# Out-projections with one 512-column matmul for the high weights, and two VectorE adds per tile

## The chip, the core and the metric

The kernel runs on one core of a Trainium2 chip. It is given one launch, and the metric is the device time of that launch in microseconds (us). TensorE (PE in the profile; its weight loads are PEld) does the matmuls, VectorE (DVE), ScalarE (ACT) and GpSimd (POOL) the elementwise work, and SyncE (SP) starts the weight transfers. Matmul results land in PSUM, 8 banks of 128 partitions by 512 float32 columns; everything else lives in SBUF.

## What is computed

A two-layer encoder trunk on 256 frames of width 1024, in float32. Each layer adds four things to a residual stream `x`; the change touches the second, the projection `@ w_out` of the 16 heads back to width 1024:

```
for i in range(DEPTH):                                  # DEPTH = 2
    x = x + 0.5 * swiglu(rmsnorm(x, ln_ffn1[i]), w_ffn1_gu[i], w_ffn1_down[i])
    h = rmsnorm(x, ln_mix[i])
    x = x + mixer(h)      # concatenate(heads of two kinds) @ w_out, w_out 1024 x 1024
    x = x + 0.5 * swiglu(rmsnorm(x, ln_ffn2[i]), w_ffn2_gu[i], w_ffn2_down[i])
    gate = jax.nn.sigmoid(rmsnorm(x, ln_ple[i]) @ w_ple_gate[i])
    x = x + gate * (p[i] @ w_ple_proj[i])
return rmsnorm(x, ln_final)
```

Layer 0 mixes with forgetting attention and stick-breaking attention, layer 1 with chunked attention and sliding-window attention.

## The kernel before

**Numbers in two parts.** TensorE multiplies in a short float format (fp32r). To keep float32 accuracy every operand is split into a high part and a low part, and a product is high weights by high activations, high weights by low activations and low weights by high activations. The residual stream lies transposed in `xT` (128 features by 8 blocks by 256 frames). `osp` holds the heads' output, with both parts side by side: for each of 8 blocks of features 256 columns high and then 256 columns low. The scaled stream for the next product is `xsA`, in the same form.

**Weights.** A ring of four slots takes chunks of 1 MB. SP loads a chunk to `raw`. ScalarE copies it, half a chunk at a time, to the high part in `wsp` (L511), VectorE subtracts that from `raw` and so makes the low part (L746), and TensorE then reads both. `advance` puts these half chunks ("units") between the other work of ScalarE and VectorE, at places written out by hand. ScalarE may overwrite a slot of `wsp` only when the tiles that read it are done.

**Two forms of product.** `product` issues three matmuls of 256 columns for one block of 128 features (L1063 to L1065), all into columns 0 to 255 of the bank. `wide_product` issues two (L1072, L1073): high weights by both activation parts, 512 columns into the whole bank, and low weights by the high part, 256 columns into the upper half of it. A reader of such a bank must add the two halves. The gate-up and down products of the feed-forward stages use `wide_product`, and `down` adds the halves to the residual on VectorE in two instructions, by way of the tile `tile_s` (L869, L872). The projections in and out of the mixers use `product`.

**The out-projection** (`mixer_out`, one function per engine). Its 8 output tiles `m` are each made in two halves of four feature blocks, since the heads of the second kind are not done when the first half starts. First half: for each `m`, TensorE does a step of the attention that still runs, with the tile put between its parts (`attention_step` with `out_half` as its `tile`), and VectorE does its part of that step and adds the tile to `xT` (L987). Second half: TensorE runs the 8 tiles one after the other, with a transpose of the layer's embedding `pin` (L1360) after the sixth; VectorE adds each tile to `xT` (L992), computes the low part of the block before (`low_part`, L810) and splits units for the chunks that come next. ScalarE, in `new_stream`, waits for each block of `xT`, writes its high part (L571) and its square (L574), and copies the next unit (L511). The tiles rotate over three PSUM banks; TensorE waits for the VectorE add that frees a bank. The next stage is the gate-up of the second feed-forward; its first tile takes the 8 blocks of `xsA` in order and waits for the low part of each.

**The attention beside the first half.** In layer 1, a head takes: TensorE scores, VectorE logits with the bias and the row's maximum (L951), ScalarE exponentials (L651, L656), VectorE sum, reciprocal and scaling (L965 to L970), TensorE transposes (L1273), ScalarE copy (L670), TensorE product with the values (L1302, L1306), and ScalarE and VectorE write it to `osp` (L680, L979). In layer 0's second group VectorE has two instructions in a head (L954, L975), ScalarE an exponential, a logarithm and the exponential L676.

All engines run their instructions in the order written; semaphores order the engines among themselves.

Of the kernel before, what the change touches and what calls it, by code (L numbers as in the profile page):

```python
# [5 lines left out]
ALU = mybir.AluOpType  # L6
# [7 lines left out]
P = 128  # L14
D_MODEL, SEQ, D_FF, D_PLE, DEPTH = 1024, 256, 2816, 256, 2
# [5 lines left out]
KD = D_MODEL // P  # L21
# [5 lines left out]
RING = 4  # L27
# [95 lines left out]
def trunk(nc, x, p, ln_ffn1, w_ffn1_gu, w_ffn1_down, ln_mix, w_in_even, b_forget, w_out_even, w_in_odd,  # L123
# [14 lines left out]
    with ExitStack() as ctx:  # L138
        def sb(name, shape, dt):
            return ctx.enter_context(nc.sbuf_tensor(name, shape, dt))  # L140

        def sem(name):
            return ctx.enter_context(nc.semaphore(name))


        xT = sb("xT", [P, KD, SEQ], F32)
# [7 lines left out]
        with ExitStack() as region:  # L154
            osp = region.enter_context(nc.sbuf_tensor("osp", [P, KD, 2, SEQ], F32R))
# [40 lines left out]
        tile_s = sb("tile_s", [P, SEQ], F32)  # L196
# [22 lines left out]
        ps = ctx.enter_context(nc.psum_tensor("ps", [P, 8, 512], F32))  # L219
# [15 lines left out]
        resid, xs_hi, xs_lo = sem("resid"), sem("xs_hi"), sem("xs_lo")  # L235
# [6 lines left out]
        half_resid, tile_half = sem("half_resid"), sem("tile_half")  # L242
# [73 lines left out]
        def out_slots(layer, m):  # L316

            i = len(IN_TILES[layer]) - FIRST_SLOT[layer] + m
            return (i,) if i < SLOTS else ()

        def out_bank(layer, u):
            return (len(IN_TILES[layer]) - 8 + u) % 3
# [414 lines left out]
        def _(dve):  # L737
            ptr = [0]

            def split_unit(u, ph, lap=0):  # L740

                c, half = u // 2, u % 2
                s, n = c % RING, ph.unit
                sl = slice(half * n, (half + 1) * n)
                dve.wait_ge(hi, u + 1 + 2 * RING * lap)
                dve.tensor_tensor(wsp[:, s, 1, sl], raw[:, s, sl], wsp[:, s, 0, sl].bitcast(F32), ALU.subtract).then_inc(lo, 1)  # L746

            def phase_of(u):
                return [ph for ph in phases if ph.c0 <= u // 2][-1]

            def advance(to):
                while ptr[0] < min(to, 2 * n_chunks):
                    split_unit(ptr[0], phase_of(ptr[0]))
                    ptr[0] += 1

            state = {"T": 0, "n": 0, "o": 0, "h": 0}
# [41 lines left out]
            def next_tile():  # L798

                state["T"] += 1  # L800
                dve.wait_ge(tile_done, state["T"])

            def low_part(norm, m):
                R = KD * norm + m
                if norm == 8:
                    return
                dve.wait_ge(xs_hi, R + 1)
                xs = stream(norm)
                dve.wait_ge(resid, R + 1)
                dve.scalar_tensor_tensor(xs[:, m, 1, :], xT[:, m], gain(norm, m), xs[:, m, 0, :].bitcast(F32),  # L810
                                         ALU.mult, ALU.subtract).then_inc(xs_lo, 1)
# [112 lines left out]
            def attention_step(layer, i, units):  # L924
# [51 lines left out]
                if 3 <= i and (g - 3) % 2 == 1:  # L976
# [2 lines left out]
                    dve.tensor_tensor(osp[:, pair % KD, 1, :], ps[:, BANK_O[pair % 2], 0:SEQ], osp[:, pair % KD, 0, :].bitcast(F32),  # L979
                                      ALU.subtract).then_inc(os_lo, 1)  # L980

            def mixer_out(ph, norm):
                for m in range(KD):
                    for i in out_slots(ph.layer, m):
                        attention_step(ph.layer, i, 2 * (ph.c0 + RING) - (m == 0))
                    next_tile()
                    dve.tensor_tensor(xT[:, m], ps[:, out_bank(ph.layer, m), 0:SEQ], xT[:, m], ALU.add).then_inc(half_resid, 1)  # L987
                    advance(2 * (ph.c0 + RING))
                for m in range(KD):
                    next_tile()  # L990
                    dve.wait_ge(half_resid, KD * ph.layer + m + 1)
                    dve.tensor_tensor(xT[:, m], ps[:, out_bank(ph.layer, KD + m), 0:SEQ], xT[:, m], ALU.add).then_inc(resid, 1)  # L992
                    if m:
                        low_part(norm, m - 1)
                    advance(2 * (ph.c0 + RING) + m // 2)
                low_part(norm, KD - 1)
                advance(2 * (ph.c0 + RING + 2))
                dve.wait_ge(p_hi, ph.layer + 1)
                dve.tensor_tensor(psp[:, :, 1, :], ps[:, 5, :].rearrange("p (k t) -> p k t", k=KPLE),
                                  psp[:, :, 0, :].bitcast(F32), ALU.subtract).then_inc(p_lo, 1)  # L1000
# [25 lines left out]
            norm = 1  # L1026
# [22 lines left out]
        def _(pe):  # L1049
# [3 lines left out]
            def reuse(bank):  # L1053
                if bank in reader:
                    pe.wait_ge(*reader[bank])

            def product(bank, weights, moving, first, last, ready=None):

                whi, wlo = weights
                if ready is not None:  # L1060
                    pe.wait_ge(*ready)
                out_ = ps[:, bank, 0:SEQ]
                pe.matmul(out_, whi, moving[:, 0, :], start=first, stop=False)  # L1063
                pe.matmul(out_, whi, moving[:, 1, :], start=False, stop=False)  # L1064
                return pe.matmul(out_, wlo, moving[:, 0, :], start=False, stop=last)  # L1065

            def wide_product(bank, weights, moving, first, last, ready=None):

                whi, wlo = weights
                if ready is not None:  # L1070
                    pe.wait_ge(*ready)
                pe.matmul(ps[:, bank, :], whi, moving.rearrange("p s t -> p (s t)"), start=first, stop=False)  # L1072
                return pe.matmul(ps[:, bank, SEQ:], wlo, moving[:, 0, :], start=False, stop=last)  # L1073

            def chunk_w(slot, k, col, width=256):
                base = k * width + col
                return wsp[:, slot, 0, base:base + P], wsp[:, slot, 1, base:base + P]
# [27 lines left out]
            def chunk_ready(c, lap=0):  # L1105
                pe.wait_ge(lo, 2 * c + 2 + 2 * RING * lap)
# [228 lines left out]
            def out_half(ph, m, half, norm):  # L1335

                bank, c = out_bank(ph.layer, KD * half + m), ph.c0 + m // 2
                chunk_ready(c)
                reuse(bank)
                for k in range(KD // 2):  # L1340
                    f = KD // 2 * half + k
                    ready = (os_lo, KD * ph.layer + f + 1) if m == 0 else None
                    mm = product(bank, chunk_w(c % RING, f, (m % 2) * P), osp[:, f], k == 0, k == KD // 2 - 1, ready)
                mm.then_inc(tile_done, 1)
                reader[bank] = (half_resid, KD * ph.layer + m + 1) if half == 0 else (resid, KD * (norm + 1) + m + 1)

# [42 lines left out]
            for m in range(KD):  # L1389
                if m >= 4:  # L1390
                    pe.wait_ge(resid, m - 3)
                for t in range(TOK):
                    mm = pe.transpose(ps[:, m % 4, t * P:(t + 1) * P], xin[:, t, m * P:(m + 1) * P], ident[:])
# [3 lines left out]
            norm = 0  # L1397
# [51 lines left out]
```

## Time and profile before

| what | value |
|---|---|
| three runs | 1095.34, 1106.65 and 1098.8 us, median 1098.8 us |
| the profiled execution | 1100.13 us, of which 1097.3 us lie between its first and its last instruction |
| busy in the span | PE 1056.0 us (96%), PEld 939.4 (86%), DVE 773.1 (70%), ACT 590.3 (54%), POOL 82.7 (8%) |
| out-projection, layer 0, with the attention beside it | 309.00 to 334.90 us: PE busy 23.11 of 25.90 us, DVE 11.49, ACT 10.63 |
| second half of it, layer 0 | 334.90 to 348.00 us: PE busy 13.10 of 13.10 us, DVE 8.57, ACT 7.19 |
| out-projection, layer 1, with the attention beside it | 831.00 to 852.90 us: PE busy 18.77 of 21.90 us, DVE 14.91, ACT 12.06 |
| second half of it, layer 1 | 852.90 to 865.00 us: PE busy 12.10 of 12.10 us, DVE 8.24, ACT 7.24 |

A row of a timeline gives the start in us from the span's start, the duration in us, the engine, the line of the kernel, the operation, the tile that it writes and those that it reads, the shape, and how many such instructions follow each other. In square brackets stands how long the engine was idle just before, and which instruction of which engine ended that. An instruction may start before the one in front of it on its engine has ended: matmuls, weight loads and VectorE's instructions overlap in part, so what an instruction takes from its engine is read from one start to the next.

### The profile page before, as it was taken

Reading aid. Unit: us, or ns where it says so; the run is one execution under the profiler, and the core shown is the slowest. Engines: PE = TensorE matmul, PEld = TensorE weight load, DVE = VectorE, ACT = ScalarE, POOL = GpSimd, SP = SyncE. Lnnn points to the kernel's source line nnn. Section 1 sums busy time; section 2 is a strip of 40 time slices with the busy share of each in tenths; the row PEclk is TensorE's granted clock in tenths of the full one; section 3 lists DMA queues with packets and bytes.
Section 4 is the critical chain, followed back from the end, with each engine's and each line's share of the span. In section 5 each row is a group of like instructions: output and inputs, shape, how many; then the busy total and the mean of one; then the engine's idle time right before and its main releaser. Section 6 shows DMA issues by size and latency. Waiting matters only on the chain. (4 is left out here: it accounts for less than half of the span.)

```text
span 1097.3 us, 18523 instructions
## 1 busy us (share of the span) xinstructions
PE 1056.0 (96%) x6691; PEld 939.4 (86%) x6691; DVE 773.1 (70%) x1361; ACT 590.3 (54%) x1027; POOL 82.7 (8%) x112
## 2 busy tenths in 40 slices
PE   4999999999989999999999999999998999999996
PEld 3888888999879888888888888888986888888886
DVE  5877766576656887865688878656767697776566
ACT  4565545534555665644565656445466665654553
POOL 4000001000002000001020000002203200000102
PEclk9999999999999999999999999999899999999998
DMA  7655446763422756447646564577633276544731
GB/s 248 216 190 191 143 137 180 230 192 120 134 93 76 229 187 207 125 141 210 216 154 209 190 206 126 146 203 223 209 105 115 87 235 198 180 137 141 219 116 39
DMA packets 225847, 183.93 MB, mean 168 GB/s; under 512 B 4648, under 2 KB 224512, under 8 KB 225792
## 3 DMA queue, kind: packets, MB, share of 16 engines
q1 hardware_dynamic: 222688, 181.45, 52.9%
q10 hardware_dynamic: 3104, 1.77, 0.6%
q8 instruction: 31, 0.51, 0.2%
q14 instruction: 24, 0.20, 0.1%
HBM read 182.02 MB, written 1.06 MB: 167 GB/s over the span
## 5 line engine op out<-in xcount | busy, mean ns | idle before, releaser
L746 DVE TENSOR_TENSOR wsp<-raw,wsp 128x1024 fp32r<-128x1024 f32 (+1 forms) x382 | 423.4, 1125 | 68.8 <-ACT wsp L511 62.1
L1072 PE MATMUL ps<-xsA,wsp 128*128 128x512 f32 x1056 | 374.9, 399 | 4.4 <-DVE wsp L746 3.9
L511 ACT ACTIVATE wsp<-raw 128x1024 fp32r<-128x1024 f32 (+1 forms) x382 | 355.7, 958 | 31.3 <-PE ps L1065 29.1
L1073 PE MATMUL ps<-xsA,wsp 128*128 128x256 f32 x1056 | 297.3, 282 | 0.0
L1072 PE MATMUL ps<-hff,wsp 128*128 128x512 f32 x704 | 246.6, 395 | 0.0
L1072 PEld LDWEIGHTS ps<-xsA,wsp 128*128 128x128 f32 x1056 | 199.2, 189 | 54.0 <-issue 5.2
L1073 PEld LDWEIGHTS ps<-xsA,wsp 128*128 128x128 f32 x1056 | 200.7, 190 | 0.0
L1073 PE MATMUL ps<-hff,wsp 128*128 128x256 f32 x704 | 197.4, 280 | 0.0
L1072 PEld LDWEIGHTS ps<-hff,wsp 128*128 128x128 f32 x704 | 132.0, 187 | 31.0
L1073 PEld LDWEIGHTS ps<-hff,wsp 128*128 128x128 f32 x704 | 133.0, 189 | 0.0
L1072 PE MATMUL ps<-xsB,wsp 128*128 128x512 f32 x352 | 124.3, 396 | 2.3 <-DVE xsB L810 2.1
L761 DVE TENSOR_TENSOR sq<-ps,sq 128x512 f32<-128x512 f32 x88 | 60.5, 687 | 88.2 <-ACT sq L527 88.2
L571 ACT ACTIVATE xsA<-xT,gains 128x256 fp32r<-128x256 f32 x56 | 28.4, 507 | 153.9 <-DVE xT L872 128.1
L527 ACT ACTIVATE sq<-ps 128x512 f32<-128x512 f32 x88 | 51.8, 588 | 108.8 <-PE ps L1073 108.8
L1063 PE MATMUL ps<-xsA,wsp 128*128 128x256 f32 x360 | 106.4, 296 | 3.5 <-DVE wsp L746 3.5
L1064 PE MATMUL ps<-xsA,wsp 128*128 128x256 f32 x360 | 103.6, 288 | 0.0
L1065 PE MATMUL ps<-xsA,wsp 128*128 128x256 f32 x360 | 103.6, 288 | 0.0
L1073 PE MATMUL ps<-xsB,wsp 128*128 128x256 f32 x352 | 99.3, 282 | 0.0
L530 ACT ACTIVATE silu<-gate_n 128x256 f32<-128x256 f32 x88 | 36.8, 418 | 84.8 <-DVE gate_n L763 84.8
L1072 PEld LDWEIGHTS ps<-xsB,wsp 128*128 128x128 f32 x352 | 66.6, 189 | 17.7 <-DVE xsB L810 2.6
L1063 PEld LDWEIGHTS ps<-xsA,wsp 128*128 128x128 f32 x360 | 71.0, 197 | 5.1 <-DVE wsp L746 3.7
L1064 PEld LDWEIGHTS ps<-xsA,wsp 128*128 128x128 f32 x360 | 71.0, 197 | 0.1
(172 smaller groups left out, 1284.9 us busy)
## 6 DMA issues: line engine op xcount, KB each, us to landing
raw<-in_w_ffn_gu_dram SPq DMA_DIRECT2D x88, 1024.0 KB, 5.1
raw<-in_w_ffn_down_dram SPq DMA_DIRECT2D x64, 704.0 KB, 4.7
raw<-in_w_in_even_dram SPq DMA_DIRECT2D x12, 1024.0 KB, 5.6
raw<-in_w_in_odd_dram SPq DMA_DIRECT2D x9, 1024.0 KB, 6.4
raw<-in_w_ple_gate_dram SPq DMA_DIRECT2D x8, 1024.0 KB, 5.9
raw<-in_w_out_even_dram SPq DMA_DIRECT2D x4, 1024.0 KB, 5.2
raw<-in_w_out_odd_dram SPq DMA_DIRECT2D x4, 1024.0 KB, 5.6
raw<-in_w_ple_proj_dram SPq DMA_DIRECT2D x2, 1024.0 KB, 4.9
```

The costliest lines, as they stand in the source:

```text
L511: act.activation(wsp[:, s, 0, half * n:(half + 1) * n], raw[:, s, half * n:(half + 1) * n], ACT.Copy).then_inc(hi, 1)
L527: act.activation(cross[:], ps[:, b:b + 3:2, SEQ:], ACT.Copy).then_inc(gu_cross, 1)
L530: act.activation(silu[:], gate_n[:, 0], ACT.Silu).then_inc(gu_silu, 1)
L571: act.activation(stream(norm)[:, m, 0, :], xT[:, m], ACT.Copy, scale=gain(norm, m)).then_inc(xs_hi, 1)
L746: dve.tensor_tensor(wsp[:, s, 1, sl], raw[:, s, sl], wsp[:, s, 0, sl].bitcast(F32), ALU.subtract).then_inc(lo, 1)
L761: dve.tensor_tensor(cross[:], ps[:, b:b + 3:2, 0:SEQ], cross[:], ALU.add).then_inc(gu_sum, 1)
L1063: pe.matmul(out_, whi, moving[:, 0, :], start=first, stop=False)
L1064: pe.matmul(out_, whi, moving[:, 1, :], start=False, stop=False)
L1065: return pe.matmul(out_, wlo, moving[:, 0, :], start=False, stop=last)
L1072: pe.matmul(ps[:, bank, :], whi, moving.rearrange("p s t -> p (s t)"), start=first, stop=False)
L1073: return pe.matmul(ps[:, bank, SEQ:], wlo, moving[:, 0, :], start=False, stop=last)
```

## The change

TensorE: `out_half` calls `wide_product` in place of `product`. A tile of four feature blocks is then 4 matmuls of 512 columns and 4 of 256, where it was 12 of 256; its result lies in the bank's two halves. VectorE: a helper `add_tile` adds one half of the bank to `xT` and leaves the sum in `tile_s`, waits for that, and adds the other half and writes `xT`. It replaces the single adds in both halves of the stage. `tile_s` is one tile, so every use but the first of a half also waits for the add before.

```diff
+            def add_tile(m, bank, done):
+                if m:
+                    dve.wait_ge(*done)
+                dve.tensor_tensor(tile_s[:], ps[:, bank, 0:SEQ], xT[:, m], ALU.add).then_inc(tile_half, 1)
+                state["h"] += 1
+                dve.wait_ge(tile_half, state["h"])
+                return dve.tensor_tensor(xT[:, m], ps[:, bank, SEQ:], tile_s[:], ALU.add)
+
             def mixer_out(ph, norm):
                 for m in range(KD):
                     for i in out_slots(ph.layer, m):
                         attention_step(ph.layer, i, 2 * (ph.c0 + RING) - (m == 0))
                     next_tile()
-                    dve.tensor_tensor(xT[:, m], ps[:, out_bank(ph.layer, m), 0:SEQ], xT[:, m], ALU.add).then_inc(half_resid, 1)
+                    add_tile(m, out_bank(ph.layer, m), (half_resid, KD * ph.layer + m)).then_inc(half_resid, 1)
                     advance(2 * (ph.c0 + RING))
+                dve.wait_ge(half_resid, KD * (ph.layer + 1))
                 for m in range(KD):
                     next_tile()
-                    dve.wait_ge(half_resid, KD * ph.layer + m + 1)
-                    dve.tensor_tensor(xT[:, m], ps[:, out_bank(ph.layer, KD + m), 0:SEQ], xT[:, m], ALU.add).then_inc(resid, 1)
+                    add_tile(m, out_bank(ph.layer, KD + m), (resid, KD * norm + m)).then_inc(resid, 1)
                     if m:
                         low_part(norm, m - 1)
                     advance(2 * (ph.c0 + RING) + m // 2)
...
-                    mm = product(bank, chunk_w(c % RING, f, (m % 2) * P), osp[:, f], k == 0, k == KD // 2 - 1, ready)
+                    mm = wide_product(bank, chunk_w(c % RING, f, (m % 2) * P), osp[:, f], k == 0, k == KD // 2 - 1, ready)
```

How VectorE's order moves, at two places. First, layer 1, first half: the fourth add of the stage (`m` = 3), between the write of a pair of heads to `osp` and the logits of the next head. Before:

```order
L970 TENSOR_SCALAR probs<-probs,rinv 128x256
L979 TENSOR_TENSOR osp<-ps,osp 128x256
L987 TENSOR_TENSOR xT<-ps,xT 128x256
L951 ISA probs,negmax<-ps,bias_swa,nsink 128x128
L951 ISA negmax 128x1
```

And now:

```order
L970 TENSOR_SCALAR probs<-probs,rinv 128x256
L979 TENSOR_TENSOR osp<-ps,osp 128x256
L986 TENSOR_TENSOR tile_s<-ps,xT 128x256
L989 TENSOR_TENSOR xT<-ps,tile_s 128x256
L951 ISA probs,negmax<-ps,bias_swa,nsink 128x128
L951 ISA negmax 128x1
```

A second add stands ahead of the next head's logits. Second, layer 0, second half, the tiles `m` = 5 and 6 with the unit behind them and the last tile's add; what each instruction waits for stands in brackets. Before:

```order
L992 TENSOR_TENSOR xT<-ps,xT 128x256 [waits half_resid,tile_done]
L810 SCALAR_TENSOR_TENSOR xsA<-xT,gains,xsA 128x256 [waits resid,xs_hi]
L992 TENSOR_TENSOR xT<-ps,xT 128x256 [waits half_resid,tile_done]
L810 SCALAR_TENSOR_TENSOR xsA<-xT,gains,xsA 128x256 [waits resid,xs_hi]
L746 TENSOR_TENSOR wsp<-raw,wsp 128x1024 [waits hi]
L992 TENSOR_TENSOR xT<-ps,xT 128x256 [waits half_resid,tile_done]
```

And now:

```order
L986 TENSOR_TENSOR tile_s<-ps,xT 128x256 [waits resid,tile_done]
L989 TENSOR_TENSOR xT<-ps,tile_s 128x256 [waits tile_half]
L810 SCALAR_TENSOR_TENSOR xsA<-xT,gains,xsA 128x256 [waits resid,xs_hi]
L986 TENSOR_TENSOR tile_s<-ps,xT 128x256 [waits resid,tile_done]
L989 TENSOR_TENSOR xT<-ps,tile_s 128x256 [waits tile_half]
L810 SCALAR_TENSOR_TENSOR xsA<-xT,gains,xsA 128x256 [waits resid,xs_hi]
L746 TENSOR_TENSOR wsp<-raw,wsp 128x1024 [waits hi]
L986 TENSOR_TENSOR tile_s<-ps,xT 128x256 [waits resid,tile_done]
L989 TENSOR_TENSOR xT<-ps,tile_s 128x256 [waits tile_half]
```

`resid` is raised by L989 alone, so ScalarE and the low part of a block start behind the second add; each single add ahead of and behind the unit is now a pair.

## Rows read from the trace of the kernel before

**Rows 1.** The page's first part: busy time, share of the span, instructions.

```profile
PE 1056.0 (96%) x6691; PEld 939.4 (86%) x6691; DVE 773.1 (70%) x1361; ACT 590.3 (54%) x1027; POOL 82.7 (8%) x112
```

**Rows 2.** Timeline of PE, a tile of the out-projection: start, duration, engine, line, operation.

```profile
339.28 0.28 PE L1063 MATMUL ps<-osp,wsp 128*128 128x256 f32 x1
...
340.72 0.28 PE L1063 MATMUL ps<-osp,wsp 128*128 128x256 f32 x1
```

**Rows 3.** Timeline of PE, wide products of two gate-up stages.

```profile
39.78 0.40 PE L1072 MATMUL ps<-xsA,wsp 128*128 128x512 f32 x1
...
42.25 0.40 PE L1072 MATMUL ps<-xsA,wsp 128*128 128x512 f32 x1
...
355.05 0.39 PE L1072 MATMUL ps<-xsA,wsp 128*128 128x512 f32 x1
...
357.47 0.40 PE L1072 MATMUL ps<-xsA,wsp 128*128 128x512 f32 x1
```

**Rows 4.** Timeline of DVE, the two adds of a tile of the down stage.

```profile
202.16 0.42 DVE L869 SCALAR_TENSOR_TENSOR tile_s<-ps,xT 128x256 f32<-128x256 f32 x1 [1.62 <-PE ps L1073]
202.62 0.43 DVE L872 SCALAR_TENSOR_TENSOR xT<-ps,tile_s 128x256 f32<-128x256 f32 x1
```

**Rows 5.** Timeline of PE, out-projection of layer 0, first half: one of its waits.

```profile
314.53 0.22 PE L1239 MATMUL ps<-mask_sb,identb 128*128 128x128 bf16 x1 [0.67 <-ACT probsT L676]
```

**Rows 6.** Timeline of DVE, out-projection of layer 1, first half.

```profile
834.66 0.41 DVE L987 TENSOR_TENSOR xT<-ps,xT 128x256 f32<-128x256 f32 x1
835.05 1.23 DVE L746 TENSOR_TENSOR wsp<-raw,wsp 128x1024 fp32r<-128x1024 f32 x1
...
841.35 0.16 DVE L965 TENSOR_TENSOR rowsum<-rowsum,sinkexp 128x2 f32<-128x2 f32 x1 [1.08 <-ACT sinkexp L656]
...
842.21 0.42 DVE L987 TENSOR_TENSOR xT<-ps,xT 128x256 f32<-128x256 f32 x1
842.54 0.35 DVE L951 CUSTOM_DVE_ANT_0 probs<-ps,bias_swa,nsink 128x128 f32<-128x128 f32 x1
...
850.18 0.42 DVE L979 TENSOR_TENSOR osp<-ps,osp 128x256 fp32r<-128x256 f32 x1 [1.16 <-ACT osp L680]
```

**Rows 7.** Timeline of PE over the same stretch, two of its waits.

```profile
831.74 0.39 PE L1063 MATMUL ps<-osp,wsp 128*128 128x256 f32 x1 [2.00 <-DVE osp L979]
...
838.99 0.55 PE L1273 MATMUL ps<-ident,probs 128*128 128x128 f32 x3 [1.25 <-DVE probs L970]
```

**Rows 8.** Timeline of DVE, out-projection of layer 0, second half.

```profile
342.62 0.41 DVE L992 TENSOR_TENSOR xT<-ps,xT 128x256 f32<-128x256 f32 x1
...
346.07 0.42 DVE L992 TENSOR_TENSOR xT<-ps,xT 128x256 f32<-128x256 f32 x1
...
348.38 1.23 DVE L746 TENSOR_TENSOR wsp<-raw,wsp 128x1024 fp32r<-128x1024 f32 x1 [0.62 <-ACT wsp L511]
349.52 0.42 DVE L992 TENSOR_TENSOR xT<-ps,xT 128x256 f32<-128x256 f32 x1
```

**Rows 9.** Timeline of ACT over the same stretch.

```profile
346.58 0.51 ACT L571 ACTIVATE xsA<-xT,gains 128x256 fp32r<-128x256 f32 x1 [0.98 <-DVE xT L992]
...
347.31 1.04 ACT L511 ACTIVATE wsp<-raw 128x1024 fp32r<-128x1024 f32 x1
```

**Rows 10.** Timeline of PE, the first gate-up tile behind it: blocks 6 and 7.

```profile
350.55 0.50 PE L1072 MATMUL ps<-xsA,wsp 128*128 128x512 f32 x1 [0.27 <-DVE xsA L810]
...
351.12 0.50 PE L1072 MATMUL ps<-xsA,wsp 128*128 128x512 f32 x1
```

**Rows 11.** Busy time by stretch: length, PE, PEld, DVE, ACT, POOL (instructions), clock, DMA share, GB/s.

```profile
566.00:570.00 4.00, 1.92 (x10) 1.20 (x8) 3.35 (x8) 2.81 (x7) 1.58 (x2) 1.00 0.08 24
570.00:572.00 2.00, 2.00 (x11) 1.65 (x10) 1.86 (x6) 2.00 (x4) 0.14 (x1) 0.74 0.00 0
572.00:574.00 2.00, 2.00 (x8) 1.71 (x7) 1.69 (x11) 0.92 (x1) 0.00 (x0) 0.50 0.70 209
831.00:851.00 20.00, 16.87 (x137) 13.90 (x139) 14.22 (x55) 11.68 (x41) 4.57 (x4) 1.00 0.33 106
```

## The prediction

> **What bounds the kernel now.** I read the page's busy times first: TensorE is busy 96% of the span, VectorE 70% [rows 1]. Over the whole kernel this says that only TensorE's time counts and that VectorE has room. But that is a mean over stages, so I read the timelines of TensorE, VectorE and ScalarE in the two out-projections, which the change touches, and looked at each of TensorE's waits for what had ended last before it.
>
> There are four stretches. In layer 0's first half TensorE waits for ScalarE's exponential [rows 5]; four such waits, and the exponential waits for TensorE's own work, so the loop runs through TensorE and ScalarE, with VectorE aside. In layer 1's first half TensorE waits for VectorE: for `osp`, and for the scaled probabilities [rows 7]. There the loop of a head is VectorE logits, ScalarE exponentials, VectorE scaling. VectorE waits 1.08 us for ScalarE in each head and then goes from one instruction to the next; the add of the out-projection is one of these, and the next head's logits start 0.33 us behind the start of the add [rows 6]. So an add that looks like filler stands in the loop that TensorE waits for.
>
> In both second halves TensorE has no gap, but the work behind it is slower. Every second tile's add starts 3.45 us after the last such add [rows 8], where TensorE makes two tiles in 2.88 us (twice the 1.44 us of rows 2). The loop is: the add at 346.07 (tile 5), ScalarE's high part of that block at 346.58, square, copy of the next unit at 347.31, VectorE's low part of that unit at 348.38, the add of tile 7 at 349.52 [rows 8, 9]. So VectorE falls behind; the first gate-up tile takes what it left, and waits for the low parts of blocks 6 and 7 [rows 10]. That is where the end of the stage is set.
>
> **What the change does, part by part.**
>
> *TensorE.* A tile before: 12 matmuls in 1.44 us, 0.360 us for a block of features [rows 2]. The wide form on `osp` is not in the trace of before; the nearest are the wide products of gate-up, with the same shapes and other activations: 7 blocks in 2.47 us (0.353) and in 2.42 us (0.346) [rows 3]. The columns are the same 768, so only the third instruction's own cost is saved: 0.007 to 0.014 us a block, I take 0.0105. There are 128 blocks (2 layers, 16 half tiles, 4 blocks): 0.9 to 1.8 us in all. Only those count that lie where TensorE sets the pace: in layer 0 the first half's 8 tiles and about 3 of the second half before VectorE falls behind, in layer 1 about 5 tiles between the last wait and that point. 16 tiles by 4 by 0.0105 is 0.67 us (0 at the least, if the wide form on `osp` saves nothing; 0.9 us at most).
>
> *VectorE, 32 adds more.* Their price depends on whether the second may follow at once. An instruction that waits for nothing starts 0.33 us behind an add [rows 6]. The second add here waits for the first, as in the down stage, where the same pair starts 0.46 us apart [rows 4]. These are the bounds; I take 0.46, since that is the same wait on the same tile with the same shape. The added wait for the add before is over when its turn comes, and the one ahead of the second half as well, so I cost them at nothing; where two tiles' adds follow directly it could cost a further 0.13 us, at no place that is waited for.
>
> The Trainium skill (VectorE: DVE Perf Modes, section "The DRAIN you can't avoid") says that a semaphore after each operation costs nothing extra over a chain without. By that the second add would cost the 0.33 us of an add that nothing waits for, and the sum below would be 4.0 instead of 5.5 us. The rows of the pair say 0.46, and I go by them.
>
> Where the 32 added instructions lie:
>
> - Layer 0, first half, 8 adds: not in the loop. VectorE's exponent inputs are ready before ScalarE's exponential is due, and TensorE waits for that exponential. Cost 0, covered by VectorE's idle time; without that cover each would cost 0.46.
> - Layer 1, first half: the adds of tiles 0 to 3 stand ahead of the logits of the next head. Behind the waiting second add are queued the logits (L951); for these ScalarE's exponentials wait, and for those VectorE's scaling and TensorE's transposes. Once, a unit stands between, and it started 0.39 us behind the add instead of 0.33: 0.06 us of cover [rows 6]. So 4 by 0.46 less 0.06, 1.78 us. The adds of tiles 4 to 7 have no logits behind them, and VectorE was idle 1.16 us before the next `osp` write [rows 6]: cost 0.
> - Second halves: ScalarE starts a block only after the second add. In the loop, tile 5's second add delays ScalarE by 0.46, so the unit, so tile 7. Tile 6's second add falls where VectorE waited 0.62 us for ScalarE [rows 8] and fits. So each turn of the loop is 0.46 longer, 3.91 us in place of 3.45. The tiles on the path are 1, 3, 5 and 7: 4 by 0.46 is 1.84 us in each layer, 3.68 in both.
>
> What is late next: the low parts of blocks 6 and 7 and so the first gate-up tile's last blocks. TensorE has been busy without a wait from there, and all that follows (the column sums, the reciprocal root, the next units) hangs on that tile or on the same adds, so I find nothing that gives the time back.
>
> *Sum.* 1.78 + 3.68 = 5.46, less 0.67 of TensorE: 4.8 us more. The profiled execution took 1100.13 us, so 1104.9; on the median of the runs, 1098.8, it is 1103.6. I give 1104.
>
> **The rivals.**
>
> *Hidden.* VectorE is idle 30% of the span and all added adds lie in that, so only TensorE's saving remains, up to 1.8 us: 1100.1 - 1.3 = 1098.8. For it: the first half of layer 0, where they do hide. Against it: in rows 6 the logits follow the add with no idle time, and in rows 8 and 9 ScalarE starts right behind the add.
>
> *Wide is much faster.* A 512-column matmul takes no longer than one of 256, so that a block falls from 0.36 to 0.24 us: 64 blocks on the path by 0.12 is 7.7 us, less the 5.5 of VectorE, 2.2 faster: 1097.9. Against it: the wide products in rows 3 take 0.353 and 0.346 with the same two matmuls. The Trainium skill (TensorE: Matmul & The Clock Gate, "Back-to-back issue gap") gives a sustained 131 ns for a 512-column matmul in a stream with weight loads; by that a block would take 0.25 us, an estimate from 0.131 and the 0.12 of a 256-column matmul. The rows disagree.
>
> *VectorE saturates.* In a turn of the second halves' loop VectorE has 0.62 us left [rows 8], of which I spend 0.46. It decides from a pair that costs over 0.62 us more than the single add, since two pairs share a turn: at 0.75, say, a turn grows by 1.5 - 0.62, 0.88 us in place of 0.46, and six turns (three in each layer) by 2.5 us: 1106.5. For it: the margin is 0.16 us. Against it: the same pair takes 0.46 in rows 4.
>
> *Slower: TensorE's clock falls.* Between 566 and 570 us TensorE was busy 1.92 of 4 us, and the granted clock then fell to 0.50, the lower of its two levels (1.2 GHz of 2.4) [rows 11]. In layer 1's first half TensorE has the same kind of gaps, one of 2.00 us [rows 7], and the clock stayed at 1.00 [rows 11]. The change lengthens three of these by 0.4 us each. If the clock fell there and stayed low over that stretch, its 16.87 us of work would take up to 33.7 of what was 20 us: 13.7 us more, 1100.1 + 4.8 + 13.7 = 1118.6. It decides only if a gap becomes longer than the 2.00 us that left the clock alone; the longest one that grows is 1.25 us, to about 1.7. A short fall as at 570 would cost under 2 us and is in the range.
>
> **How the numbers follow.** The forecast 0.60, hidden 0.14, saturated 0.14, wide much faster 0.03, the clock 0.06, anything else 0.03. The forecast's own range is 1101 (0.33 for an add, 4.0 - 0.06, and 1.4 of TensorE's saving, on the median) to 1106 (nothing saved, on the profiled time). The range reaches to hidden and saturated, and since the three runs of before lie 1095 to 1107, a little beyond: 1097 to 1110. It leaves out the clock and the tails, under 0.2. A change of 1%, 11 us, is about what a measurement here can tell from none. Only the clock and a bad draw reach that upward (0.08), and next to nothing downward (0.02).
>
> **What would show it.** Right: 128 matmuls of 512 columns from `osp`, a block in 0.346 to 0.353 us; VectorE's pairs 0.46 us apart; in layer 1 the heads' logits about 0.46 us further from one another than before; in the second halves 3.9 us from tile 5's first add to tile 7's; a wait of TensorE of about 1.5 us in the first gate-up tile of each layer, in place of the 0.27 us of rows 10. The prediction falls if that wait stays small, if the logits keep their distance, if a block of `osp` takes 0.3 us or less, or if the granted clock falls in either stretch.

## The result and the profile after

The changed kernel takes 1106.8 us (median of 20 runs, 1098.9 to 1114.4), the kernel before 1098.9 us (median of 20 runs, 1094.7 to 1106.9). The ratio of the mean times is 1.0061, 95% interval 1.0036 to 1.0085: 6.7 us slower, 4.0 to 9.3 (the two medians lie 7.9 us apart, within that interval). Forecast were 1104.0 us, 4.8 us slower on the profiled time, in a range of 1097 to 1110. So the time lies in the range and the sign is right; 2 us are missing from the sum.

The page's first part, busy time as in [rows 1]: 128 matmuls fewer, 32 VectorE instructions more, and TensorE and VectorE busy 4.1 and 14.5 us longer.

```profile
PE 1060.1 (96%) x6563; PEld 934.4 (84%) x6563; DVE 787.6 (71%) x1393; ACT 590.4 (53%) x1027; POOL 83.4 (8%) x112
```

The lines have moved: the two adds are L986 and L989, `wide_product` L1081 and L1082, the column sums L1101. Timeline of TensorE, layer 1, `osp` as a wide product (start, duration, engine, line, operation), to hold against [rows 2]:

```profile
860.35 0.39 PE L1081 MATMUL ps<-osp,wsp 128*128 128x512 f32 x1
...
863.18 0.40 PE L1081 MATMUL ps<-osp,wsp 128*128 128x512 f32 x1
```

These are 8 blocks apart: 2.83 us, 0.354 a block, against 0.360 before. Timeline of VectorE, layer 1, first half, the counterpart of [rows 6]:

```profile
846.31 0.41 DVE L986 TENSOR_TENSOR tile_s<-ps,xT 128x256 f32<-128x256 f32 x1
846.76 0.42 DVE L989 TENSOR_TENSOR xT<-ps,tile_s 128x256 f32<-128x256 f32 x1
847.10 0.34 DVE L951 CUSTOM_DVE_ANT_0 probs<-ps,bias_swa,nsink 128x128 f32<-128x128 f32 x1
...
848.93 0.16 DVE L965 TENSOR_TENSOR rowsum<-rowsum,sinkexp 128x2 f32<-128x2 f32 x1 [1.08 <-ACT sinkexp L656]
...
850.58 0.34 DVE L951 CUSTOM_DVE_ANT_0 probs<-ps,bias_swa,nsink 128x128 f32<-128x128 f32 x1
...
858.66 0.42 DVE L979 TENSOR_TENSOR osp<-ps,osp 128x256 fp32r<-128x256 f32 x1 [0.69 <-ACT osp L680]
859.00 0.41 DVE L986 TENSOR_TENSOR tile_s<-ps,xT 128x256 f32<-128x256 f32 x1
859.45 0.42 DVE L989 TENSOR_TENSOR xT<-ps,tile_s 128x256 f32<-128x256 f32 x1
859.98 0.42 DVE L986 TENSOR_TENSOR tile_s<-ps,xT 128x256 f32<-128x256 f32 x1
...
860.78 0.41 DVE L979 TENSOR_TENSOR osp<-ps,osp 128x256 fp32r<-128x256 f32 x1
```

The pair starts 0.45 us apart, and the logits follow 0.34 behind the second add. The wait for ScalarE is 1.08 as before: the loop is the same, and longer by the second add. At the end VectorE waits 0.69 us where it waited 1.16, and the last `osp` write, at 860.78, waits no more. The same rows of before, two heads' logits and the last `osp` write:

```profile
836.19 0.34 DVE L951 CUSTOM_DVE_ANT_0 probs<-ps,bias_swa,nsink 128x128 f32<-128x128 f32 x1
...
839.51 0.34 DVE L951 CUSTOM_DVE_ANT_0 probs<-ps,bias_swa,nsink 128x128 f32<-128x128 f32 x1
...
852.10 0.42 DVE L979 TENSOR_TENSOR osp<-ps,osp 128x256 fp32r<-128x256 f32 x1 [0.82 <-ACT osp L680]
```

The logits after these, at 842.54 [rows 6], are 3.03 us behind those at 839.51; the same two are 3.48 us apart now.

Timeline of VectorE, layer 0, second half, the counterpart of [rows 8]:

```profile
345.62 0.41 DVE L986 TENSOR_TENSOR tile_s<-ps,xT 128x256 f32<-128x256 f32 x1
346.06 0.42 DVE L989 TENSOR_TENSOR xT<-ps,tile_s 128x256 f32<-128x256 f32 x1
...
347.59 0.89 DVE L810 SCALAR_TENSOR_TENSOR xsA<-xT,gains,xsA 128x256 fp32r<-128x256 f32 x1
348.40 1.21 DVE L746 TENSOR_TENSOR wsp<-raw,wsp 128x1024 fp32r<-128x1024 f32 x1
349.54 0.41 DVE L986 TENSOR_TENSOR tile_s<-ps,xT 128x256 f32<-128x256 f32 x1
```

and of ScalarE, the copy of that unit, the counterpart of [rows 9]:

```profile
347.30 1.04 ACT L511 ACTIVATE wsp<-raw 128x1024 fp32r<-128x1024 f32 x1
```

From tile 5's first add to tile 7's are 3.92 us, where it was 3.45. The unit (L746) no longer waits for ScalarE; it waited 0.62 before. ScalarE's copy still ends just ahead of it, at 348.34, so the loop through ScalarE is the one of before, and longer by the second add.

Timeline of TensorE, the waits of the first gate-up tile of layer 0 (first two rows) and of layer 1 (the rest), the counterpart of [rows 10]:

```profile
347.77 0.47 PE L1081 MATMUL ps<-xsA,wsp 128*128 128x512 f32 x1 [1.19 <-issue]
...
350.86 0.50 PE L1081 MATMUL ps<-xsA,wsp 128*128 128x512 f32 x1 [0.73 <-DVE xsA L810]
...
877.61 0.50 PE L1081 MATMUL ps<-xsA,wsp 128*128 128x512 f32 x1 [1.71 <-DVE xsA L810]
...
878.34 0.50 PE L1081 MATMUL ps<-xsA,wsp 128*128 128x512 f32 x1
...
878.94 0.61 PE L1101 MATMUL ps<-cumtri,sqsum 128*128 128x1 f32 x4
```

In layer 0 the lateness is paid in two pieces, the first of them at the tile's start; in layer 1 in one piece of 1.71 us, in front of block 6. What the clock did around that wait, and in layer 1's first half, stands in the busy time by stretch (length, PE, PEld, DVE, ACT, POOL, granted clock, DMA share, GB/s), the counterpart of [rows 11]:

```profile
838.00:840.00 2.00, 1.81 (x11) 1.22 (x13) 2.00 (x7) 1.44 (x7) 1.11 (x1) 0.77 0.97 336
840.00:842.00 2.00, 2.00 (x14) 1.14 (x10) 1.86 (x6) 1.30 (x2) 0.97 (x1) 0.50 0.49 168
...
876.00:878.00 2.00, 0.39 (x2) 0.30 (x2) 1.72 (x5) 0.74 (x3) 0.95 (x1) 1.00 0.54 185
878.00:880.00 2.00, 1.89 (x11) 1.32 (x10) 1.23 (x2) 2.00 (x4) 0.73 (x1) 1.00 0.03 8
880.00:882.00 2.00, 2.00 (x9) 1.66 (x8) 1.79 (x9) 2.00 (x3) 0.00 (x0) 0.51 0.18 37
```

The granted clock falls to 0.50 (1.2 of 2.4 GHz) twice: near 839 us and behind the 1.71 us wait, at 880. The profile of before has neither fall: its clock was 1.00 from 831 to 851 [rows 11], and around the first gate-up tile of layer 1:

```profile
866.00:876.00 10.00, 9.73 (x57) 8.00 (x56) 6.82 (x23) 7.08 (x11) 1.81 (x2) 1.00 0.52 170
```

### The profile page after: what moved, and what is told of

The parts are those of the page before. It is cut to its first block and busy times, and to the rows that moved or that the text cites. A ratio compares the mean times of both kernels' runs of the same rounds, so it can differ in the third digit from the quotient of the medians.

```text
span 1105.8 us, 18313 instructions
## 1 busy us (share of the span) xinstructions
PE 1060.1 (96%) x6563; PEld 934.4 (84%) x6563; DVE 787.6 (71%) x1393; ACT 590.4 (53%) x1027; POOL 83.4 (8%) x112
## 3 DMA queue, kind: packets, MB, share of 16 engines
q10 hardware_dynamic: 3104, 1.77, 0.6%
## 5 line engine op out<-in xcount | busy, mean ns | idle before, releaser
L746 DVE TENSOR_TENSOR wsp<-raw,wsp 128x1024 fp32r<-128x1024 f32 (+1 forms) x382 | 423.9, 1126 | 66.6 <-ACT wsp L511 60.1
L1081 PE MATMUL ps<-xsA,wsp 128*128 128x512 f32 x1056 | 376.4, 401 | 7.9 <-DVE wsp L746 4.1
L1082 PE MATMUL ps<-xsA,wsp 128*128 128x256 f32 x1056 | 296.9, 281 | 0.0
L1081 PEld LDWEIGHTS ps<-xsA,wsp 128*128 128x128 f32 x1056 | 200.2, 190 | 59.2 <-issue 7.0
L1081 PE MATMUL ps<-hff,wsp 128*128 128x512 f32 x704 | 246.6, 395 | 0.0
L1082 PEld LDWEIGHTS ps<-xsA,wsp 128*128 128x128 f32 x1056 | 200.8, 190 | 0.0
L1082 PE MATMUL ps<-hff,wsp 128*128 128x256 f32 x704 | 196.9, 280 | 0.0
L1081 PEld LDWEIGHTS ps<-hff,wsp 128*128 128x128 f32 x704 | 132.1, 188 | 31.4
L1082 PEld LDWEIGHTS ps<-hff,wsp 128*128 128x128 f32 x704 | 132.8, 189 | 0.0
L1081 PE MATMUL ps<-xsB,wsp 128*128 128x512 f32 x352 | 125.4, 399 | 2.3 <-DVE xsB L810 2.1
L1082 PE MATMUL ps<-xsB,wsp 128*128 128x256 f32 x352 | 99.7, 283 | 0.0
L1081 PEld LDWEIGHTS ps<-xsB,wsp 128*128 128x128 f32 x352 | 67.2, 191 | 17.8 <-DVE xsB L810 2.6
```

## How the stages are compared

The whole span is a poor yardstick for some 5 us: the feed-forward stages, which the change does not touch, can differ by over 3 us each from one execution to the next (last section). So each kernel's profile is compared with that of before stage by stage, by starts on VectorE: layer 0's out-projection from the fifth `osp` write to the low part of block 7; layer 1's first half from its third `osp` write to its last; its second half from there to the low part of block 7; and the first gate-up tile behind it from there to the write of `rstd`. In us more than before; "other" is layer 0's first gate-up tile:

```
                       layer 0  layer 1 1st  layer 1 2nd  gate-up L1  other   sum
after                   +1.63      +2.24        +1.58       +1.57      0.00  +7.02
after, again            +1.64      +1.95        +1.60       +2.79      0.00  +7.98
wide, one add           -0.24      -0.04        -0.05       +0.10      0.00  -0.23
narrow, two adds        +1.85      +2.53        +1.69       +1.64     +0.10  +7.81
first half only         -0.15      +2.01        -0.24        0.00      0.00  +1.62
second half only        +1.81       0.00        +1.84       +1.63     +0.09  +5.37
wide, rearranged        +0.50      -1.55        +0.45        0.00      0.00  -0.60
narrow, rearranged      -1.15      -2.00        -1.14       +0.13     +0.13  -4.03
the same, again         -1.12      -2.01        -1.13       +0.13     +0.11  -4.02
units only              +0.49      +1.96        +0.44       +0.10      0.00  +2.99
late adds only          +1.63      -1.53        +1.59       +2.84     +0.10  +4.63
```

After's 7.02 agrees with the 6.7 us that the runs show.

## The experiments

**Which part costs: the wide matmuls or the second add?** My theory was that the second add costs what it adds to VectorE's loops and that the wide form gives next to nothing; the rival was that the wide form itself matters, or that VectorE's adds are hidden. The first kernel has the wide matmuls and a single add; the add takes columns 0 to 255 of the bank, and the upper half, with the two products that have a low part, is left out of the result.

```diff
-                    mm = product(bank, chunk_w(c % RING, f, (m % 2) * P), osp[:, f], k == 0, k == KD // 2 - 1, ready)
+                    mm = wide_product(bank, chunk_w(c % RING, f, (m % 2) * P), osp[:, f], k == 0, k == KD // 2 - 1, ready)
```

> TensorE's part of the change alone: the wide products in both out-projections, and one VectorE add per tile as before. That add takes the lower half of the bank only, so the two products with a low part are left out of the result. Theory A (the second add in VectorE's loops costs the time): 0.7 to 1.8 us faster than before, that is a ratio of 0.998 to 0.999; the second halves' turn stays at 3.45 us from tile 5's add to tile 7's, the heads' logits in layer 1 keep their distances, and TensorE's wait in the first gate-up tile stays at 0.2 to 0.4 us. Theory B (the wide product itself costs the time, by its bank of 512 columns or its longer tail before the add may start): 3 to 7 us slower than before, with the second halves' turn above 3.7 us. Theory C (chance of the clock alone): the same as before within 2 us in either direction, and falls of the clock at the out-projections as in the changed kernel.

Measured: ratio 0.9991 (0.9966 to 1.0016), 1.0 us faster with an interval that holds zero; the stages give 0.23 us, less than the 0.7 expected at the least. The second kernel keeps the narrow matmuls of before and has two adds, the second with the bank multiplied by zero, so that the result stays.

```diff
-                    mm = wide_product(bank, chunk_w(c % RING, f, (m % 2) * P), osp[:, f], k == 0, k == KD // 2 - 1, ready)
+                    mm = product(bank, chunk_w(c % RING, f, (m % 2) * P), osp[:, f], k == 0, k == KD // 2 - 1, ready)
...
-                return dve.tensor_tensor(xT[:, m], ps[:, bank, SEQ:], tile_s[:], ALU.add)
+                return dve.scalar_tensor_tensor(xT[:, m], ps[:, bank, 0:SEQ], 0.0, tile_s[:], ALU.mult, ALU.add)
```

> VectorE's part alone: the three 256-column products as before, and two VectorE instructions per tile by way of tile_s (the second adds zero times the bank to it, so nothing is left out). Theory A: 5.5 us slower than before (ratio 1.004 to 1.007), more than the changed kernel by the 0.7 us of TensorE: the stretch of heads in layer 1 is 1.8 us longer, each second half 1.8 us; pairs 0.46 us apart; turn 3.9 us. Theory B: the same as before, within 1.5 us. Theory C: the same as before within 2 us.

Measured: ratio 1.0067 (1.0040 to 1.0094), 7.4 us slower, with pairs 0.44 to 0.46 us apart as in the changed kernel. That is above the 5.5 us expected, which left the clock out: 1.64 us stand in the gate-up column, behind a fall of the clock. The second add alone makes the whole loss; the wide form gives back between 0.2 us (alone) and 0.8 us (the sums 7.81 and 7.02). Timeline of TensorE and busy time by stretch, this kernel, layer 1's first gate-up tile:

```profile
878.15 0.50 PE L1081 MATMUL ps<-xsA,wsp 128*128 128x512 f32 x1 [1.70 <-DVE xsA L810]
```

```profile
878.00:880.00 2.00, 1.74 (x8) 1.11 (x9) 0.98 (x3) 2.00 (x5) 0.73 (x1) 0.96 0.00 0
880.00:882.00 2.00, 2.00 (x7) 1.71 (x8) 1.90 (x6) 2.00 (x4) 0.00 (x0) 0.50 0.04 8
```

The wait and the fall of the clock behind it are those of after, with out-projection matmuls of 256 columns: neither comes from the wide form.

**Where it costs.** The change made in the first half alone, and in the second half alone.

```diff
-                    mm = wide_product(bank, chunk_w(c % RING, f, (m % 2) * P), osp[:, f], k == 0, k == KD // 2 - 1, ready)
+                    mm = (wide_product if half == 0 else product)(bank, chunk_w(c % RING, f, (m % 2) * P), osp[:, f], k == 0, k == KD // 2 - 1, ready)
```

This half has the pair of adds, the other one the single add of before; in the second of the two kernels it is `half == 1`.

> The change in the first half of both out-projections alone (wide product and two adds), the second half as before. Read from the profile, stage by stage. Theory A: layer 0 no loss, 0.2 to 0.5 us faster up to the last tile; layer 1's first half 1.5 to 2.1 us longer; the second halves as before (turn 3.45 us, TensorE's wait in the first gate-up tile under 0.6 us). Sum about 1.3 us slower. Theory B: both layers' first halves longer by about the same.

> The change in the second half of both out-projections alone, the first half as before. Read from the profile. Theory A: first halves as before; each second half 1.5 to 1.8 us longer up to the last low part, turn 3.9 us, TensorE waits 1.3 to 1.8 us in the first gate-up tile or for the bank ahead of it. Sum about 3.3 us slower. If the longer wait of TensorE makes the granted clock fall behind it, a further 1.5 us in a layer where it does. Theory B: the second halves as before, with a change at TensorE's own tiles.

One run each, 1100.3 and 1105.7 us. The stages add up: layer 0, -0.15 + 1.81 = 1.66, and after has 1.63; layer 1 with both halves, 1.77 + 1.84 = 3.61, and after, again, has 3.55. Timeline of VectorE, first half only: two heads' logits in layer 1.

```profile
839.36 0.35 DVE L951 CUSTOM_DVE_ANT_0 probs<-ps,bias_swa,nsink 128x128 f32<-128x128 f32 x1
...
843.15 0.34 DVE L951 CUSTOM_DVE_ANT_0 probs<-ps,bias_swa,nsink 128x128 f32<-128x128 f32 x1
```

They are 3.79 us apart, 0.47 more than the 3.32 of before (836.19 and 839.51 above). Timeline of TensorE and busy time by stretch, second half only, layer 1's first gate-up tile:

```profile
872.16 0.50 PE L1081 MATMUL ps<-xsA,wsp 128*128 128x512 f32 x1 [1.71 <-DVE xsA L810]
```

```profile
872.00:874.00 2.00, 1.73 (x9) 1.10 (x9) 0.99 (x3) 2.00 (x5) 0.73 (x1) 1.00 0.00 0
874.00:876.00 2.00, 2.00 (x8) 1.71 (x9) 1.90 (x6) 2.00 (x4) 0.00 (x0) 0.51 0.00 0
```

So the fall behind the gate-up wait belongs to the second half, and costs 1.63 us there with the first half as it was before.

**Taking the add out of the loops.** If the adds cost only by their place, other places must be cheaper. Two edits. Late adds: in layer 1's first half a tile's add is kept back and issued behind the next head's logits, and with it the unit that stands behind the first of these adds [rows 6]. Units: in the second half VectorE has two units between the tiles in place of three, and two behind the last low part in place of one; the low part of the embedding moves from there to VectorE's wait for the reciprocal root, just ahead of `rstd`.

```diff
+                if held is not None:
+                    held()
                 advance(units)
...
-                        attention_step(ph.layer, i, 2 * (ph.c0 + RING) - (m == 0))
+                        attention_step(ph.layer, i, 2 * (ph.c0 + RING) - (m == 0), held)
+                    late.append(m)
+                    if not (ph.layer == 1 and m + 1 < KD and out_slots(1, m + 1)[0] < 2 * HEADS):
+                        held()
...
-                    advance(2 * (ph.c0 + RING) + m // 2)
+                    advance(2 * (ph.c0 + RING) + min(m // 2, 2))
```

`held` issues the adds that `late` holds; it runs right behind the logits. ScalarE's units are moved as VectorE's. Both edits with the changed kernel's out-projection; both with that of before; and each edit alone on the changed kernel:

> The changed kernel with its two adds taken out of both loops. In layer 1's first half VectorE puts a tile's adds behind the next head's logits, where it waits for ScalarE. In the second halves only two units stand between the tiles, and the other two come behind the last low part; the low part of the embedding is moved into the wait for the reciprocal root. Theory A (place of the adds, not their number): layer 1's heads 1.5 to 2.5 us shorter than in the kernel before, the second halves within 0.5 us of before, no fall of the clock at the first gate-up tile; in all 1 to 3 us faster than before (ratio 0.997 to 0.999) and 7 to 9 us faster than the changed kernel. Rival: the units that come later hold up the column sums' chain and give back about 1 us in each layer; then the same as before.

> The kernel before (three matmuls, one add) with the same rearrangement. Theory A: the loops still have the single add in them in the kernel before, 0.33 us a link, and a unit of 1.2 us in the heads' loop: layer 1's heads 2 to 2.5 us shorter, each second half 0.5 to 1 us shorter; in all 3 to 4 us faster than before (ratio 0.996 to 0.998). Rival: as above, the later units give back about 1 us in each layer; then 1 to 2 us faster.

> The changed kernel with the second halves' rearrangement alone. From the profile: the last low part of layer 1 comes 1.3 to 1.8 us earlier than in the changed kernel after the same start, TensorE's one long wait of 1.7 us in the first gate-up tile shrinks below 0.7 us, and with it the fall of the clock behind it goes (1.6 us). If the clock falls there all the same, it hangs on something else than that wait. Layer 1's heads stay 2 us longer than before.

> The changed kernel with the adds of layer 1's first half alone put behind the next head's logits. From the profile: that stretch 1.5 to 2.5 us shorter than in the kernel before and 3.3 to 4.5 us shorter than in the changed one; the second halves and the clock's fall at the first gate-up tile of layer 1 stay as in the changed kernel.

Measured: wide and rearranged 1.0004 (0.9979 to 1.0029), level with before; narrow and rearranged 0.9977 (0.9947 to 1.0006); units only and late adds only one run each, 1097.3 and 1103.1 us. Late adds turn the first half of layer 1 from +1.95 (without a fall of the clock) to about -1.5 us; the units take the second halves from +1.6 to +0.45. For wide and rearranged, 1 to 3 us faster than before was expected, and this was not seen: its stages give 0.60. Nor is it the rival that took the rest, since the later units cost nothing in the two gate-up columns (0.00). Timeline of VectorE, narrow and rearranged, layer 1, first half:

```profile
834.46 0.34 DVE L959 CUSTOM_DVE_ANT_0 probs<-ps,bias_swa,nsink 128x128 f32<-128x128 f32 x1
...
835.13 0.42 DVE L997 TENSOR_TENSOR xT<-ps,xT 128x256 f32<-128x256 f32 x1
836.29 0.16 DVE L975 TENSOR_TENSOR rowsum<-rowsum,sinkexp 128x2 f32<-128x2 f32 x1 [0.74 <-ACT sinkexp L656]
...
837.15 0.34 DVE L959 CUSTOM_DVE_ANT_0 probs<-ps,bias_swa,nsink 128x128 f32<-128x128 f32 x1
```

The add now lies in the wait for ScalarE, which shrinks from 1.08 to 0.74, and the logits are 2.69 us apart in place of 3.03: the add's whole 0.34 is gone from the loop. So it is in three heads, 1.00 us together; another 1.01 us of the stage's 2.00 come in the first head, where an add and a unit leave the loop together. What the unit alone gives there was not tried. Timeline of TensorE and busy time by stretch, units only, layer 1's first gate-up tile:

```profile
868.40 0.50 PE L1086 MATMUL ps<-xsA,wsp 128*128 128x512 f32 x1 [0.57 <-DVE xsA L811]
```

```profile
868.00:870.00 2.00, 1.49 (x7) 0.86 (x7) 0.98 (x3) 1.95 (x4) 0.79 (x2) 1.00 0.46 160
870.00:872.00 2.00, 2.00 (x14) 1.77 (x14) 2.00 (x2) 2.00 (x3) 0.00 (x0) 1.00 0.03 8
```

and the same of late adds only:

```profile
868.58 0.50 PE L1093 MATMUL ps<-xsA,wsp 128*128 128x512 f32 x1 [1.70 <-DVE xsA L810]
```

```profile
868.00:870.00 2.00, 1.31 (x4) 0.90 (x5) 1.01 (x3) 1.77 (x4) 0.72 (x1) 0.78 0.01 4
870.00:872.00 2.00, 2.00 (x9) 1.84 (x8) 1.94 (x4) 2.00 (x3) 0.00 (x0) 0.50 0.04 8
```

With the same two adds the wait is 0.57 us and the clock stays, or it is 1.70 us and the clock falls: at this place the fall goes with the long wait, and that can be removed without removing the adds.

**The rearranged kernel of before timed again, and a second profile of the changed kernel.**

> The kernel before with the rearrangement once more, for the size of its gain: in the first profile the three stretches that it touches were 1.0, 2.0 and 1.0 us shorter than in the kernel before, so 4.0 us together and a ratio of 0.9964. If the later units took something back elsewhere, the ratio lies at 0.998 or above.

> The changed kernel once more, to see which parts repeat. The longer loops: second halves 1.5 to 1.9 us, layer 1's heads 1.8 to 2.3 us over the kernel before, each within 0.2 us of the first profile but for a fall of the clock. If TensorE's 1.7 us wait in layer 1's first gate-up tile makes the clock fall, it falls there again; if the fall there was chance, it need not. The speed of the feed-forward stages (a block in 0.347 or 0.353 us) has no ground to be the same as in the first profile.

Measured: the rearranged kernel 0.9970 (0.9952 to 0.9989), 3.3 us faster than before (1.2 to 5.3); its stages give 4.0 us in both profiles. It is the fastest of all these kernels. The changed kernel, again, took 1106.4 us in its one run. Its clock did not fall in layer 1's first half and fell again behind the gate-up wait, this time for longer: that stretch is 2.79 us longer than before, where the first profile has 1.57.

## Why the prediction was right, and where it was off

**TensorE's saving: right in kind, too large.** A block of `osp` takes 0.354 us, as the wide rows of before said; the saving on 0.360 is 0.006, below the 0.0105 I took. Of the 0.67 us in the sum 0.33 are there (0.24 + 0.04 + 0.05, wide with one add). The much faster wide form is excluded: by the sustained 131 ns of the Trainium skill (TensorE: Matmul & The Clock Gate, "Back-to-back issue gap") a block would take 0.25 us, an estimate from 0.131 and the 0.12 of a 256-column matmul; here it takes 0.354.

**The pair of adds: right.** 0.44 to 0.46 us from the first to the second, as in the down stage [rows 4], then 0.34 to what follows. By the Trainium skill (VectorE: DVE Perf Modes, "The DRAIN you can't avoid"), as I had used it, the second add would have cost the 0.33 of an add that nothing waits for; the rows disagree with that use, by 0.12 us a pair. Whether the same pair without a semaphore is any faster, which is what that section of the Trainium skill compares, no run here shows.

**Layer 0, first half, costed at 0: right for the heads.** From the fifth `osp` write to the last, after is 0.07 us longer and, again, 0.08. With two adds and narrow matmuls the first two of the three steps between these writes take 9.44 and 7.64 us, before 9.45 and 7.65: there the adds are hidden. The last step takes 2.12 in place of 1.91, for the reason given next; the wide form gives back 0.13 ahead of it.

**Layer 1, first half, 1.78 us: right, with one cover overdrawn.** First half only: the four heads' logits come 0.39, 0.47, 0.47 and 0.46 us later each, 1.79 together. Behind them I had costed the adds of tiles 4 to 7 at nothing because of the 1.16 us of idle time ahead of an `osp` write. That held for one pair. But ahead of the last `osp` write stand two pairs, and VectorE had waited 0.82 us there before; two adds more take 0.90, and between the pairs lie 0.20 more than between single adds (859.45 to 859.98 in after, 0.53 in place of 0.33), which I had named at 0.13 and placed nowhere that is waited for. Together they use up that wait, and the write comes 0.20 later (2.12 us behind the write before it, where it was 1.92). The second half gets that back: it is 0.24 shorter in first half only, and 1.58 to 1.60 longer in the changed kernel where second half only has 1.84. So the overdrawn cover costs nothing in the end.

**Second halves, 1.84 us each: right.** Second half only has 1.81 (layer 0) and 1.84. The turn is 3.92 to 3.95 us, forecast 3.91. VectorE did not saturate into a longer turn, as the pair stayed at 0.45; but the unit starts without a wait, where I had left 0.16 of the 0.62 us of room: the low part ahead of it now takes 0.89 us, the one in the same place before 0.47. What lengthens it, and whether any room is left, the rows do not say.

**The clock: the step that failed.** I wrote that the clock "decides only if a gap becomes longer than the 2.00 us that left the clock alone". The wait for `osp` in layer 1's first half is 2.00 to 2.04 us long in every kernel; the clock fell right behind it in two of the twelve profiles (after, narrow two adds) and stayed up in the other ten. The wait of 1.25 us in [rows 7] did grow to about 1.7, as forecast: it is 1.67 to 1.69 us in first half only, units only and after, again. Behind it the clock stayed up in two of these and fell in units only:

```profile
838.04 0.55 PE L1287 MATMUL ps<-ident,probs 128*128 128x128 f32 x3 [1.69 <-DVE probs L978]
```

```profile
838.00:840.00 2.00, 1.42 (x13) 0.89 (x13) 1.75 (x7) 0.53 (x3) 0.13 (x1) 1.00 0.89 311
840.00:842.00 2.00, 2.00 (x9) 1.26 (x10) 1.07 (x5) 1.20 (x5) 1.03 (x1) 0.52 0.00 0
```

A wait of 1.70 or 1.71 us in layer 1's first gate-up tile was followed by a fall in all five profiles that have it (after, after again, narrow two adds, second half only, late adds only), and in none of the seven where that wait is 0.57 us or less. In layer 0's first gate-up tile, with the lateness in two pieces, no profile has a fall. So the length of one gap does not decide: waits of 1.67 to 1.71 us were followed by a fall five times in five at one place and once in three at another, and the longer one twice in twelve. What else does is not settled here; the rows show only that in layer 1's gate-up tile single blocks and the column sums stand close behind the wait, with pauses between them (877.61, 878.34 and 878.94 in after). I had forecast this very wait, at about 1.5 us, and never set it against the clock, since I weighed the clock for layer 1's first half alone. The size of what I called a short fall was right: under 2 us, here 1.57 to 1.64, with 2.8 us when it lasted longer.

Put together: without any fall the two stages of after, again, cost 1.64 + 3.55 = 5.2 us, forecast 4.8; of the 0.4 between them TensorE's smaller saving is 0.34. The fall adds 1.6 to 2.8. In the first profile the fall near 839 us adds some 0.3 more: the first unit of the half then waits 0.20 us for ScalarE's copy. 5.2 and 1.6 make 6.8, and measured is 6.7; with an interval of 4.0 to 9.3 that close an agreement is luck, and it is the stages that bear the account.

**Of the signs named beforehand**, all came true: the number of the wide matmuls and their pace (0.354, at the upper edge of what I gave), pairs 0.45 apart, logits 0.46 further apart, a turn of 3.9 us, and a wait in each first gate-up tile, 1.92 us in two pieces in layer 0 (the trace names no releaser of the first; by `out_bank` this tile's bank was last tile 6's in layer 0 and tile 5's in layer 1, and the wait ends 0.10 us behind tile 6's second add, so I take it to be for the bank) and 1.71 us in layer 1. The sign against it, a falling clock, came true as well; it did not overturn the forecast, as it added to the loss in place of making it.

## What to carry to other kernels

An engine that is busy 70% of the span can still set the pace of a stage; before an instruction is added to it, look at what stands behind that instruction in program order, and whether its next wait is long enough for all that is put ahead of it, counting two tiles in a row as two. Where a wait of the matmul engine is made longer, hold the whole stretch around it against stretches where the clock fell, and price a short fall (here 1.6 to 2.8 us) beside the wait itself. Moving an add behind the instruction for which the other engine waits was worth 0.34 us a head; the wide form saved 0.006 us a block, 0.02 for the tile that is added there.

## What the runs showed of the hardware

The feed-forward stages run at one of two steady paces, with no wait and with the clock at 1.00 in both. Timeline of TensorE, layer 0's second feed-forward, 10 blocks of the same code in the profile of before, then of after:

```profile
400.70 0.39 PE L1072 MATMUL ps<-xsA,wsp 128*128 128x512 f32 x1
...
404.16 0.39 PE L1072 MATMUL ps<-xsA,wsp 128*128 128x512 f32 x1
```

```profile
400.85 0.40 PE L1081 MATMUL ps<-xsA,wsp 128*128 128x512 f32 x1
...
404.38 0.40 PE L1081 MATMUL ps<-xsA,wsp 128*128 128x512 f32 x1
```

That is 0.346 and 0.353 us a block. A stage keeps its pace over its whole length, so that the two differ by over 3 us by the end of it: this stage is 3.3 us longer in after, and the last one 3.3 us shorter. [rows 3] show both paces within one execution, which I had read as the spread of one. Over the twelve profiles the four feed-forward stages took either pace in seven patterns, and the same kernel either pace (the changed kernel and the rearranged one ran their first feed-forward at 0.353 in one profile and at 0.347 in the other). It would account for much of the 12 us between the fastest and slowest run of before; that was not tried, and what chooses the pace stays open. The granted clock also falls outside the stages compared here, and not alike in each execution: at about 16 us in four of the twelve profiles (after, wide one add, narrow two adds, late adds only), and near 570 us in all but the two of the rearranged kernel of before.
